# Two fused transformer blocks on one core: the last feed-forward by seven products of 128 columns instead of eight

## The chip, the cores and the metric

One core of a Trainium2 chip (trn2). The metric is the device time of one execution in microseconds (us); lower is better. All arithmetic is float32. TensorE is called PE, VectorE DVE, ScalarE ACT, GpSimd POOL, and the queue that starts DMAs SP.

## What is computed

Two blocks follow each other on 256 tokens of width 1024. The change lies in the last third of block 2, its feed-forward with a gated, short causal convolution (width 2816, so 22 tiles of 128 channels for the gate and 22 for the value):

```python
def conv_ffn(h, w_up, conv_w, conv_b, w_down):
    u = h @ w_up                                  # 256 x 1024 @ 1024 x 5632
    u = lax.conv_general_dilated(u, conv_w[:, None, :], window_strides=(1,),
        padding=[(CONV_W - 1, 0)], dimension_numbers=('NWC', 'WIO', 'NWC'),
        feature_group_count=2 * D_FF_2) + conv_b  # 3 taps
    gate, val = jnp.split(u, 2, axis=-1)
    return (jax.nn.silu(gate) * val) @ w_down     # 256 x 2816 @ 2816 x 1024

x = x + conv_ffn(rms_norm_2(x, norm_ffn[l]), ...)
return rms_norm_2(x, norm_final)
```

## The kernel before, in words

Activations are kept transposed: 128 channels on the partitions, tokens along the free axis, in tiles `xT` (residual), `hT` (normed input), `arena`, `spare`, `aux`, `raw`. Every weight tile is 128x128. They are packed in the order of use (`weight_stream`) into chunks of 16 tiles, 1 MB each, and SP brings them in order into a ring of four chunks; the semaphore `chunks_used` counts the chunks that PE has left, and frees their place. Each engine has its own instruction list, written out by hand, and the engines meet by semaphores only: a PSUM bank has one semaphore for "full" (`finished`) and one for "free" (`taken`). Nearly all DVE instructions wait for the one before them (`did`, with `wait`).

In the feed-forward of block 2, PE makes 44 output tiles on the way up (tile 2i is gate i, tile 2i+1 value i; here "step i" is the pair), each of 8 matmuls of a 128x128 weight by 128x256 activations (`plain`), in one bank of six in turn. The input is `hT` without the scale of the norm; DVE multiplies by it (`rinv`) while it takes a tile out of PSUM (L2396), then does the three taps (L2399, L2401, L2402); ACT does the silu of the gate (L1718); DVE multiplies gate and value into `fhid` (L2406, semaphore `fgate`). The way down (`with_squares("down", ...)`) is 8 output tiles of 22 matmuls of 128x256; DVE adds each to the residual (L2135), ACT squares it, POOL sums the squares, and after the last tile PE, ACT and DVE do the final norm.

Block 1's feed-forward already has another form, on which the prediction draws. A product of 2x2 blocks is done with seven products instead of eight (`PRODUCTS`); in layer l = 1 a block is 128 tokens wide, so each matmul is 128x128 by 128x128. For each group of 16 weight tiles (four in each of four roles; one chunk, here a "quad") `weight_sums(n)` makes three sums of weights and one in place, by 4 DVE instructions on 128x512 (L2019 to L2022); PE needs them from its third product on (semaphore `quad_sums`), and `weight_sums(n + 2)` follows after quad n, since there are two buffers `sums`. Activations need four differences as well: on DVE for the first layer's input, on POOL for the hidden ones (L1770 to L1773, semaphore `hid_forms`). A quad fills 7 x 128 columns, two banks. ACT copies the first product out (`first_product`, L1401), and DVE makes the four result blocks by 7 additions (`combined`, L2043 to L2051), six of which need the quad's end.

Of the kernel before, what the change touches and what calls it, by code (L numbers as in the profile page):

```python
# [27 lines left out]
P = 128  # L28
# [70 lines left out]
def mlp_order(l):  # L99

    halves = 2 if l == 0 else 1
    per = PAIRS1 // halves
    out = []
    for hf in range(halves):
        out += [("m1", hf, p, 0, 1) for p in range(hf * per, hf * per + per)]
        out += [("m2", hf, p, g, per // 4) for p in range(PAIRS2) for g in range(per // 4)]
    return out


def weight_stream():  # L110
# [135 lines left out]
    gemm("xo", "xa_wo_2", 0, D, D)  # L246
    for i in range(FT2):
        for s in range(2):
            for k in range(KD):
                out.append((("up", 0, 2 * i + s, k), "ffn_w_up_2", 0, [(k * P, P, s * DFF2 + i * P, P)]))  # L250
    gemm("down", "ffn_w_down_2", 0, DFF2, D)
# [71 lines left out]
def two_blocks(nc, weights, vectors, table_in, x_in, ctx_in, mem_in, c_in, s5b_in, s5c_in, out):  # L323
# [3 lines left out]
    with ExitStack() as ctx:  # L327
# [71 lines left out]
        quads = [(l,) + step for l in range(LAYERS) for step in mlp_order(l)]  # L399
# [50 lines left out]
        def spage(i):  # L450
# [57 lines left out]
        fc = spflat[:, 2304:2304 + 4 * T].rearrange("p (n t) -> p n t", t=T)  # L508

# [11 lines left out]
                  "pos_loaded", "square_sums", "rv_inverse", "h_half", "h_forms", "quad_sums", "first_product", "hid_forms", "x_next", "xmax", "xprob", "fconv", "fsilu", "fgate", "gains", "conv_first", "result")  # L521
# [13 lines left out]
        def bank(key):  # L535
            return ps[:, plan[key][0], :]
# [45 lines left out]
        def _(pe):  # L582
# [736 lines left out]
        def _(act):  # L1319
# [400 lines left out]
            for n in range(KD):  # L1720
                squares(n, xs, ("down", n))
# [4 lines left out]
        def _(pool):  # L1726
# [77 lines left out]
            for norm in (6, 7, 8):  # L1804
                square_sum(norm, xs)


        @block.vector
        def _(dve):
# [107 lines left out]
            for l in range(LAYERS):  # L1917
# [106 lines left out]
                def combined(l, what, hf, p):  # L2024
# [10 lines left out]
                    if what == "m1":  # L2035
                        q = p - hf * (PAIRS1 // 2)
                        c11, c12 = hid_tile(l, 2 * q)[:, 0:w], hid_tile(l, 2 * q)[:, w:2 * w]
                        c21, c22 = hid_tile(l, 2 * q + 1)[:, 0:w], hid_tile(l, 2 * q + 1)[:, w:2 * w]
                    else:
                        c11, c12, c21, c22 = (scratch(l, 4 + i) for i in range(4))  # L2040
# [10 lines left out]
                    did(tt(c21, u3, product("p4"), ALU.add), key=of("p4"))  # L2051
                    if what == "m2":
# [79 lines left out]
            def residual2(name):  # L2132
                for n in range(KD):
# [255 lines left out]
            did(v.memset(fu[:, :, 0:2], 0.0), "fconv")  # L2389
            for i in range(FT2 + 1):  # L2390
                if i < FT2:
                    for s_ in range(2):
                        m = 2 * i + s_
                        finished(dve, ("up", m))
                        u = fu[:, m % 8, :]
                        did(tt(u[:, 2:T + 2], bank(("up", m))[:, 0:T], rinv[:, xs], ALU.mult), key=("up", m))  # L2396
                        dst = fc[:, m % 4, :]
                        t_ = s_ * FT2 + i
                        did(ts(dst, u[:, 2:T + 2], col("ffn_conv_2", 0, 2 * 2 * FT2 + t_), col("ffn_conv_b_2", 0, t_), ALU.mult,  # L2399
                               ALU.add))  # L2400
                        did(stt(dst, u[:, 1:T + 1], col("ffn_conv_2", 0, 2 * FT2 + t_), dst, ALU.mult, ALU.add))  # L2401
                        did(stt(dst, u[:, 0:T], col("ffn_conv_2", 0, t_), dst, ALU.mult, ALU.add), "fconv")  # L2402
# [4 lines left out]
            residual2("down")  # L2407
# [108 lines left out]
```

## Time and profile before

| | us |
|---|---|
| median of 3 runs | 1827.55 (1825.62 to 1827.57) |
| profiled execution, its own time | 1828.44 |
| its span | 1826.6 |
| PE busy | 1748.8 (96%) |
| DVE busy | 903.4 (49%) |
| ACT busy | 406.7 (22%) |
| POOL busy | 294.9 (16%) |

Busy times are shares of the span; a PE matmul in float32 stands in the trace as two instructions, so "x16" is eight matmuls. Starts are in us from the span's start. Of a group of instructions the trace gives the first start and the time until the last end; for the pitch of back-to-back work starts are compared, since an instruction's own duration overlaps the next.

### The profile page before, as it was taken

The numbers are of one execution on the slowest core, as the hardware profiler recorded it, in microseconds if no ns is written. First come the engines' busy times: TensorE is split into PE (matmuls) and PEld (weight loads), VectorE is DVE, ScalarE is ACT, GpSimd is POOL, SyncE is SP. The second block draws the span as 40 slices with busy tenths as digits, with TensorE's granted clock in tenths as the row PEclk, the third lists the DMA queues.
The fourth block names the chain that finished last, engine by engine and source line by source line (L and its number), as shares of the span: only waits on it lengthen the run. The fifth ranks groups of instructions, "written<-read, shape, count | busy, mean of one in ns | idle before, by whom it ended". The sixth has DMA issues, their size and how long they took to land.

```text
span 1826.6 us, 25990 instructions
## 1 busy us (share of the span) xinstructions
PE 1748.8 (96%) x10484; PEld 1385.8 (76%) x10484; DVE 903.4 (49%) x1740; ACT 406.7 (22%) x773; POOL 294.9 (16%) x305
## 2 busy tenths in 40 slices
PE   7999999899999999899899999999998999999997
PEld 5434454488888888665799998877887787888886
DVE  1147552364576434476378755287831433255511
ACT  1312453222111210226322101323421102100000
POOL 0100262122001211004224201077000000000000
PEclk9999999999999999999999999999999999999999
DMA  7875272232233222330345455334222443344443
GB/s 279 305 307 204 107 276 108 69 116 92 101 130 115 93 73 89 139 138 24 116 144 179 164 165 200 123 137 139 94 71 71 158 144 114 116 148 152 161 142 112
DMA packets 38704, 256.22 MB, mean 140 GB/s; under 512 B 4128, under 2 KB 7328, under 8 KB 9024
## 3 DMA queue, kind: packets, MB, share of 16 engines
q1 hardware_dynamic: 36240, 240.86, 37.6%
q0 software_dynamic: 1776, 9.57, 1.4%
q10 hardware_dynamic: 576, 4.19, 0.5%
q8 instruction: 83, 1.36, 0.3%
q14 instruction: 29, 0.24, 0.0%
HBM read 247.27 MB, written 7.34 MB: 139 GB/s over the span
## 4 chain that ended last, share of the span: by engine, by line
PE 85%; DVE 8%; ACT 3%; DMA 1%; issue 1%; POOL 1%; SPq 0%; ACTq 0%; DVEq 0%; POOLq 0%
PE ps L625 84%; PE ps L825 1%; POOL aux L1751 1%; DMA xT<-x_t 1%; DVE aux L1977 1%; DMA ring<-weights 0%; DVE arena L1978 0%; DVE arena L1979 0%; ACT hT L1393 0%; POOL aux L1734 0%; DVE ring L2020 0%; DVE rinv L1831 0%; DVE aux L1886 0%; DVE aux L1882 0%; DVE aux L1883 0%
## 5 line engine op out<-in xcount | busy, mean ns | idle before, releaser
L625 PE MATMUL ps<-hT,ring 128*128 128x256 f32 (+3 forms) x3184 | 734.4, 389 | 15.6 <-ACT hT L1393 4.7
L625 PEld LDWEIGHTS ps<-hT,ring 128*128 128x128 f32 (+1 forms) x3184 | 569.9, 192 | 169.1 <-issue 103.3
L625 PE MATMUL ps<-arena,ring 128*128 128x256 f32 (+3 forms) x1884 | 380.1, 358 | 5.3 <-DVE arena L1979 3.8
L625 PEld LDWEIGHTS ps<-arena,ring 128*128 128x128 f32 (+1 forms) x1884 | 317.7, 190 | 58.7 <-issue 13.3
L1734 POOL TENSOR_TENSOR aux<-aux 128x256 f32<-128x256 f32 (+1 forms) x46 | 48.9, 1063 | 615.2 <-ACT aux L1328 546.3
L625 PE MATMUL ps<-arena,sums 128*128 128x256 f32 (+1 forms) x768 | 136.5, 327 | 1.3 <-DVE aux L2043 1.3
L625 PEld LDWEIGHTS ps<-arena,sums 128*128 128x128 f32 x768 | 118.2, 191 | 12.3 <-DVE aux L2043 2.5
L1328 ACT ACTIVATE aux<-xT 128x256 f32<-128x256 f32 (+1 forms) x64 | 30.9, 493 | 262.8 <-DVE xT L2141 90.2
L1751 POOL TENSOR_SCALAR aux<-aux,small 128x512 f32<-128x512 f32 (+1 forms) x48 | 71.4, 1494 | 108.1 <-DVE small L1995 107.3
L625 PE MATMUL ps<-hT,sums 128*128 128x128 f32 (+1 forms) x512 | 81.0, 307 | 3.5 <-DVE arena L2043 3.1
L1770 POOL TENSOR_TENSOR arena<-arena 128x256 f32<-128x256 f32 (+1 forms) x32 | 27.0, 845 | 338.4 <-ACT arena L1515 338.4
L625 PEld LDWEIGHTS ps<-hT,sums 128*128 128x128 f32 x512 | 71.6, 196 | 7.9 <-DVE arena L2043 3.5
L1948 DVE SCALAR_TENSOR_TENSOR arena<-arena,vec 128x512 f32<-128x512 f32 (+1 forms) x120 | 73.6, 614 | 3.2
L1514 ACT ACTIVATE arena<-arena 128x1024 f32<-128x1024 f32 (+1 forms) x32 | 27.0, 844 | 211.4 <-DVE arena L2051 211.4
L2019 DVE TENSOR_TENSOR sums<-ring 128x512 f32<-128x512 f32 x64 | 44.3, 692 | 56.4 <-PE ps L625 55.3
L2045 DVE TENSOR_TENSOR aux<-aux,ps 128x256 f32<-128x256 f32 x24 | 10.1, 421 | 107.2 <-PE ps L625 107.0
L625 PE MATMUL ps<-spare,ring 128*128 128x256 f32 x256 | 60.6, 379 | 1.0 <-DVE spare L2083 1.0
L625 PE MATMUL ps<-arena 64*64 64x64 f32 (+3 forms) x1264 | 55.5, 231 | 2.7 <-issue 1.9
L625 PE MATMUL ps<-spare,sums 128*128 128x256 f32 x256 | 57.9, 379 | 0.0
L1988 DVE TENSOR_REDUCE small<-ps 128x1 f32<-128x512 f32 (+1 forms) x48 | 28.9, 602 | 55.6 <-PE ps L625 54.6
L625 PEld LDWEIGHTS ps<-arena 64*64 64x64 f32 (+2 forms) x1264 | 49.7, 140 | 8.6 <-issue 7.2
L2021 DVE TENSOR_TENSOR sums<-ring 128x512 f32<-128x512 f32 x64 | 53.7, 839 | 2.2
(352 smaller groups left out, 1817.7 us busy)
## 6 DMA issues: line engine op xcount, KB each, us to landing
ring<-weights SPq DMA_DIRECT2D x224, 1024.0 KB, 4.9
kept_turns<-aux ACTq DMA_DIRECT2D x4, 1024.0 KB, 5.5
arena<-kept_turns POOLq DMA_DIRECT2D x6, 512.0 KB, 6.6
kept_keys_values<-spare POOLq DMA_DIRECT2D x1, 2048.0 KB, 8.1
arena<-kept_keys_values POOLq DMA_DIRECT2D x1, 2048.0 KB, 9.5
tab<-tables SPq DMA_DIRECT2D x1, 1344.0 KB, 13.7
arena<-mem_t SPq DMA_DIRECT2D x2, 512.0 KB, 5.5
xT<-ctx_t SPq DMA_DIRECT2D x1, 1024.0 KB, 9.2
```

What stands on the lines that cost most here:

```text
L625: ins = nc.tensor.matmul(o_, lhsT, rhs, start=start, stop=stop, skip_group_check=True)
L825: ins = nc.tensor.transpose(o_[:, kt * P:(kt + 1) * P], prob[:, t % 4, kt * P:(kt + 1) * P], table("ident"))
L1328: did(f(sq[:, k, s], xT[:, k, s], ACT.Square), "squares", wait=False)
L1514: did(f(two, two, ACT.Relu))
L1734: did(nc.gpsimd.tensor_tensor(sq[:, 0, s], sq[:, 0, s], sq[:, k, s], ALU.add), "square_sums" if k == SUMMED[norm] - 1 else None)
L1751: did(nc.gpsimd.tensor_scalar(prob[:, t % 4, 0:nk], prob[:, t % 4, 0:nk], small[:, 3, t:t + 1], None, ALU.mult), "prob_ready", wait=False)
L1770: did(nc.gpsimd.tensor_tensor(t1, b12, b11, ALU.subtract))
L1948: did(v.scalar_tensor_tensor(dst, src, w, dst, ALU.mult, ALU.add), name)
L1977: did(v.tensor_tensor(roped[64:96, s], bank(key)[96:128, s], sines[:, s], ALU.mult))
L1988: did(v.reduce_max(small[:, 2, j:j + 1], bank(("s", l, j))[:, 0:nk], AX))
L2019: did(tt(s3, a11, a21, ALU.subtract))
L2021: did(tt(s2, a21, a11, ALU.subtract))
```

## The change

On the way up, steps 0, 1, 2 and every even step stay as they are; steps 3, 5, ..., 21 (ten) become one quad each: rows are the two halves of the 1024 inputs, columns gate i and value i, and the two halves of the tokens are the columns of the activations. On the way down, output tiles 0 to 5 become three pairs, each of three quads (with 4, 4 and 3 rows; the third has four tiles of padding), and tiles 6 and 7 stay plain. What goes with it:

- The scale is applied to the input once (`scaled_forms(0)`, 8 DVE instructions, `h_scaled`), and used from step 3 on; four differences of it are made by `scaled_forms(1)`. From step 3 on the plain tiles are copied out of PSUM by ACT instead of DVE.
- DVE gets `weight_sums` for 19 quads (ten up, nine down) and `combined` for 13 (ten up, three down); ACT 13 `first_product` and 18 tile copies; POOL four differences for each of 11 pairs of hidden tiles.
- The stream of weights is filled up to a whole chunk ahead of the feed-forward; it has 224 chunks before and after.

```diff
+UP_RAW = 3
+UP_SEVEN = tuple(range(UP_RAW, FT2, 2))
+DOWN_PAIRS, DOWN_GROUPS = 3, 3
+def ffn_order():
+    out = [("up", 0, i, 0, 1) for i in UP_SEVEN]
+    return out + [("dn", 0, p, g, DOWN_GROUPS) for p in range(DOWN_PAIRS) for g in range(DOWN_GROUPS)]
+def down_rows(g):
+    return min(4, FT2 // 2 - 4 * g)
...
@@ PE
-            for m in range(2 * FT2):
-                plain("up", 0, m, ("up", m), ready=(lambda k: pe.wait_ge(S["h2_ready"], 2 * KD + k + 1)) if m == 0 else None)
-            with_squares("down", "down", FT2, lambda k: fhid[:, k, :], lambda k: pe.wait_ge(S["fgate"], k + 1), 8)
+            def seven(what, p, g, groups, rows, rhs):
+                n_quad = quad_first[LAYERS, 0, what, p, g]
+                for i, (wf, af) in enumerate(PRODUCTS):
...
+                    for j in range(rows):
...
+                        if i == 2 and j == 0:
+                            pe.wait_ge(S["quad_sums"], n_quad + 1)
+                        mm(bank(key)[:, o:o + P], lhsT, r, g == 0 and o == 0 and j == 0, g == groups - 1 and j == rows - 1,
+                           key if closes and j == rows - 1 else None)
...
+                if p == 0 and form == "t1":
+                    pe.wait_ge(S["hid_forms"], LAYERS * PAIRS1 + kp + 1)
...
+            for i in range(FT2):
+                if i == UP_RAW:
+                    pe.wait_ge(S["h_scaled"], KD)
+                if i in UP_SEVEN:
+                    seven("up", i, 0, 1, 4, lambda form, j: up_act(form, j, i))
+                    continue
+                for m in (2 * i, 2 * i + 1):
+                    plain("up", 0, m, ("up", m), rhs=hs if i < UP_RAW else (lambda k: h_scaled[:, k, :]),
+                          ready=(lambda k: pe.wait_ge(S["h2_ready"], 2 * KD + k + 1)) if m == 0 else None)
+            for p in range(DOWN_PAIRS):
+                for g in range(DOWN_GROUPS):
+                    seven("dn", p, g, DOWN_GROUPS, down_rows(g), lambda form, j: down_act(form, 4 * g + j, p))
+            for n in range(2 * DOWN_PAIRS, KD):
+                plain("down", 0, n, ("down", n), K=FT2, rhs=lambda k: fhid[:, k, :])
+            for n in range(SUMMED[8] - 1, KD):
+                norm_stat_step(("st", 8), 8, n, xs)
@@ ACT
+                if i in UP_SEVEN:
+                    if i > UP_SEVEN[0]:
+                        taken(act, ("up", LAYERS, 0, i - 2, 1))
+                    first_product(LAYERS, "up", 0, i)
+                elif UP_RAW <= i < FT2:
+                    for m in (2 * i, 2 * i + 1):
+                        copied(("up", m), fu[:, m % 8, 2:T + 2])
@@ POOL
+            for kp in range(FT2 // 2):
+                pool.wait_ge(S["fgate"], 2 * kp + 2)
...
+                did(nc.gpsimd.tensor_tensor(t1, b12, b11, ALU.subtract))
+                did(nc.gpsimd.tensor_tensor(t3, b22, b12, ALU.subtract), wait=False)
+                did(nc.gpsimd.tensor_tensor(t2, b22, t1, ALU.subtract))
+                did(nc.gpsimd.tensor_tensor(t4, b21, t2, ALU.subtract), "hid_forms", wait=False)
@@ DVE
             for i in range(FT2 + 1):
+                if i in UP_SEVEN:
+                    combined(LAYERS, "up", 0, i)
                 if i < FT2:
+                    if i + 2 in UP_SEVEN:
+                        weight_sums(quad_first[LAYERS, 0, "up", i + 2, 0])
+                    if i + 2 >= FT2:
+                        weight_sums(down_first + i + 2 - FT2)
                     for s_ in range(2):
                         m = 2 * i + s_
...
+                        if i < UP_RAW:
+                            finished(dve, ("up", m))
+                            did(tt(fu[:, m % 8, 2:T + 2], bank(("up", m))[:, 0:T], rinv[:, xs], ALU.mult), key=("up", m))
+                        elif i not in UP_SEVEN:
+                            taken(dve, ("up", m))
+                        conv_tile(m, i, s_)
                 if i >= 1:
                     dve.wait_ge(S["fsilu"], i)
                     c = 2 * ((i - 1) % 2)
                     did(tt(fhid[:, i - 1, :], fc[:, c, :], fc[:, c + 1, :], ALU.mult), "fgate")
-            residual2("down")
+                scaled_forms(i)
+            n_down = DOWN_PAIRS * DOWN_GROUPS
+            for n in range(n_down):
+                p, g = divmod(n, DOWN_GROUPS)
+                if g == DOWN_GROUPS - 1:
+                    combined(LAYERS, "dn", 0, p)
+                if n + 2 < n_down:
+                    weight_sums(down_first + n + 2)
+            residual2("down", 2 * DOWN_PAIRS)
```

How this stands on two engines follows; line numbers of the changed kernel are its own (L666 is its matmul, L625 before). PE before, from the cross attention's last projection to the end; `hT` is the input on the way up, `arena` the hidden tiles on the way down.

```order
L625 MATMUL ps<-arena,ring 128x256 x64
L625 MATMUL ps<-aux,tab 128x256 x2
L625 MATMUL ps<-hT,ring 128x256 x352
L625 MATMUL ps<-arena,ring 128x256 x176
L625 MATMUL ps<-aux,tab 128x256 x2
```

The two long rows are the 352 and 176 matmuls that the change works on; the `aux,tab` rows are the norms' sums, which stay.

PE of the changed kernel, steps 0 to 4 on the way up (`sums` are the summed weights, `xT` holds the differences of the input):

```order
L666 MATMUL ps<-hT,ring 128x256 x48
L666 MATMUL ps<-hT,ring 128x128 x8
L666 MATMUL ps<-hT,sums 128x128 x4
L666 MATMUL ps<-xT,ring 128x128 x4
L666 MATMUL ps<-xT,sums 128x128 x8
L666 MATMUL ps<-xT,ring 128x128 x4
L666 MATMUL ps<-hT,ring 128x256 x16
```

Of the 352 matmuls of 256 columns on the way up 192 stay, and each of the ten quads puts 28 of 128 columns in the place of 16 of 256. On the way down three times 77 of 128 columns stand for three times 44 of 256.

DVE before, one step on the way up:

```order
L2396 TENSOR_TENSOR spare<-ps,rinv 128x256
L2399 TENSOR_SCALAR spare<-spare,vec 128x256
L2401 SCALAR_TENSOR_TENSOR spare<-spare,vec 128x256
L2402 SCALAR_TENSOR_TENSOR spare<-spare,vec 128x256
L2396 TENSOR_TENSOR spare<-ps,rinv 128x256
L2399 TENSOR_SCALAR spare<-spare,vec 128x256
L2401 SCALAR_TENSOR_TENSOR spare<-spare,vec 128x256
L2402 SCALAR_TENSOR_TENSOR spare<-spare,vec 128x256
L2406 TENSOR_TENSOR arena<-spare 128x256
```

DVE takes each tile out of PSUM itself here, with the scale.

DVE of the changed kernel, the start of step 3, which the seven tap and gate instructions of the step follow (L2542 to L2544 twice, L2566):

```order
L2172 TENSOR_TENSOR spare<-raw,ps 128x128
L2174 TENSOR_TENSOR raw<-raw,ps 128x128
L2175 TENSOR_TENSOR raw<-raw,ps 128x128
L2176 TENSOR_TENSOR raw<-raw,ps 128x128
L2177 TENSOR_TENSOR spare<-raw,ps 128x128
L2178 TENSOR_TENSOR spare<-raw,ps 128x128
L2180 TENSOR_TENSOR spare<-raw,ps 128x128
L2145 TENSOR_TENSOR sums<-ring 128x512
L2146 TENSOR_TENSOR ring<-ring 128x512
L2147 TENSOR_TENSOR sums<-ring 128x512
L2148 TENSOR_TENSOR sums<-ring,sums 128x512
```

The two multiplications by `rinv` are gone from every step from 3 on, and a quad's step has seven additions and four weight sums in front of its taps.

## Rows read from the trace of the kernel before

**Rows 1.** The page: busy time of each engine, and the chain that ended last.

```profile
PE 1748.8 (96%) x10484; PEld 1385.8 (76%) x10484; DVE 903.4 (49%) x1740; ACT 406.7 (22%) x773; POOL 294.9 (16%) x305
...
PE 85%; DVE 8%; ACT 3%; DMA 1%; issue 1%; POOL 1%; SPq 0%; ACTq 0%; DVEq 0%; POOLq 0%
```

**Rows 2.** The chain from 1500 us on: start, us, what.

```profile
1585.54 228.63 PE ps L625 x1058
```

**Rows 3.** Timeline, way up: start, us, what; first and last tile's L2396.

```profile
1586.08 20.24 PE L625 MATMUL ps<-hT,ring 128*128 128x256 f32 x93
...
1589.80 0.43 DVE L2396 TENSOR_TENSOR spare<-ps,rinv 128x256 f32<-128x256 f32 x1 [1.12 <-PE ps L625]
...
1738.29 0.43 DVE L2396 TENSOR_TENSOR spare<-ps,rinv 128x256 f32<-128x256 f32 x1 [1.54 <-PE ps L625]
```

**Rows 4.** Timeline, way down: the second and the seventh tile's addition.

```profile
1757.22 0.42 DVE L2135 TENSOR_TENSOR xT<-ps,xT 128x256 f32<-128x256 f32 x1 [9.00 <-PE ps L625]
...
1804.70 0.42 DVE L2135 TENSOR_TENSOR xT<-ps,xT 128x256 f32<-128x256 f32 x1 [9.07 <-PE ps L625]
```

**Rows 5.** Timeline of PE, block 1's quads in layer 1.

```profile
922.38 1.95 PE L625 MATMUL ps<-hT,sums 128*128 128x128 f32 x16
...
955.44 2.84 PE L625 MATMUL ps<-hT,ring 128*128 128x128 f32 x24
...
1116.24 1.95 PE L625 MATMUL ps<-arena,sums 128*128 128x128 f32 x16
```

**Rows 6.** Timeline of DVE, one tile and the gate on the way up.

```profile
1655.41 0.42 DVE L2396 TENSOR_TENSOR spare<-ps,rinv 128x256 f32<-128x256 f32 x1 [1.54 <-PE ps L625]
1655.87 0.41 DVE L2399 TENSOR_SCALAR spare<-spare,vec 128x256 f32<-128x256 f32 x1
1656.32 0.48 DVE L2401 SCALAR_TENSOR_TENSOR spare<-spare,vec 128x256 f32<-128x256 f32 x1
1656.84 0.48 DVE L2402 SCALAR_TENSOR_TENSOR spare<-spare,vec 128x256 f32<-128x256 f32 x1
1657.36 0.42 DVE L2406 TENSOR_TENSOR arena<-spare 128x256 f32<-128x256 f32 x1
```

**Rows 7.** Timeline of DVE, block 1's quad: additions, weight sums, next quad's first addition.

```profile
956.60 0.29 DVE L2045 TENSOR_TENSOR raw<-raw,ps 128x128 f32<-128x128 f32 x1 [0.89 <-PE ps L625]
...
958.53 0.69 DVE L2019 TENSOR_TENSOR sums<-ring 128x512 f32<-128x512 f32 x1
...
959.98 0.92 DVE L2021 TENSOR_TENSOR sums<-ring 128x512 f32<-128x512 f32 x1
960.93 0.83 DVE L2022 TENSOR_TENSOR sums<-ring,sums 128x512 f32<-128x512 f32 x1
961.69 0.27 DVE L2043 TENSOR_TENSOR arena<-raw,ps 128x128 f32<-128x128 f32 x1
```

**Rows 8.** Timeline of DVE: weight sums beside a POOL sum of squares, and alone.

```profile
1073.34 1.64 DVE L2021 TENSOR_TENSOR sums<-ring 128x512 f32<-128x512 f32 x1
1075.02 1.64 DVE L2022 TENSOR_TENSOR sums<-ring,sums 128x512 f32<-128x512 f32 x1
1076.58 0.68 DVE L2019 TENSOR_TENSOR sums<-ring 128x512 f32<-128x512 f32 x1
...
1078.75 0.69 DVE L2022 TENSOR_TENSOR sums<-ring,sums 128x512 f32<-128x512 f32 x1
```

**Rows 9.** Timeline of POOL: block 1's differences, and a sum of squares.

```profile
959.90 0.46 POOL L1770 TENSOR_TENSOR arena<-arena 128x128 f32<-128x128 f32 x1 [3.54 <-ACT arena L1515]
...
962.16 0.46 POOL L1773 TENSOR_TENSOR arena<-arena 128x128 f32<-128x128 f32 x1
...
1073.02 3.08 POOL L1734 TENSOR_TENSOR aux<-aux 128x512 f32<-128x512 f32 x2 [22.16 <-ACT aux L1524]
```

**Rows 10.** Timeline: eight unchained DVE instructions of 128x256.

```profile
1818.15 3.26 DVE L2411 SCALAR_TENSOR_TENSOR xT<-xT,vec,rinv 128x256 f32<-128x256 f32 x8
```

**Rows 11.** DMA issues of 1585 to 1815 us: count, KB each, us to landing.

```profile
ring<-weights SPq DMA_DIRECT2D x31, 1024.0 KB, 4.9
```

More of the change, by code:

```diff
@@ L246, in weight_stream @@
     gemm("xo", "xa_wo_2", 0, D, D)
+    whole()
     for i in range(FT2):
+        if i in UP_SEVEN:
+            for role in range(4):
+                for j in range(4):
+                    r, c = j + 4 * (role % 2), (role // 2) * DFF2 + i * P
+                    out.append((("up", LAYERS, 0, i, 0, role, j), "ffn_w_up_2", 0, [(r * P, P, c, P)]))
+            continue
         for s in range(2):
@@ L250, in weight_stream @@
                 out.append((("up", 0, 2 * i + s, k), "ffn_w_up_2", 0, [(k * P, P, s * DFF2 + i * P, P)]))
-    gemm("down", "ffn_w_down_2", 0, DFF2, D)
+    for p in range(DOWN_PAIRS):
+        for g in range(DOWN_GROUPS):
+            for role in range(4):
+                for j in range(4):
+                    if j >= down_rows(g):
+                        out.append((("pad", len(out)), None, 0, []))
+                        continue
+                    r, c = 2 * (4 * g + j) + role % 2, 2 * p + role // 2
+                    out.append((("dn", LAYERS, 0, p, g, role, j), "ffn_w_down_2", 0, [(r * P, P, c * P, P)]))
+    for n in range(2 * DOWN_PAIRS, KD):
+        for k in range(FT2):
+            out.append((("down", 0, n, k), "ffn_w_down_2", 0, [(k * P, P, n * P, P)]))
     while len(out) % (TILES_PER_CHUNK * SLOTS):
@@ L397, in two_blocks @@
         cs = rawf[:, 0:KD * CS_WIDE].rearrange("p (k c) -> p k c", c=CS_WIDE)
-        quads = [(l,) + step for l in range(LAYERS) for step in mlp_order(l)]
+        quads = [(l,) + step for l in range(LAYERS) for step in mlp_order(l)] + [(LAYERS,) + step for step in ffn_order()]
         quad_chunk = [at[(what, l, hf, p, g, 0, 0)] // TILES_PER_CHUNK for l, what, hf, p, g, _ in quads]
@@ L1718, in _, with squares_of_down @@
                     did(f(fc[:, c, :], fc[:, c, :], ACT.Silu), "fsilu", wait=False)
-            table_of(ACT.Sqrt)
-            for n in range(KD):
+                if i in UP_SEVEN:
[5 more added lines that the diff above has]
+                        copied(("up", m), fu[:, m % 8, 2:T + 2])
+            table_of(ACT.Sqrt)
+            def squares_of_down(n):
+                act.wait_ge(S["x_next"], (LAYERS + 1) * KD + n + 1)
+                squares(n, xs)
+            taken(act, ("up", LAYERS, 0, UP_SEVEN[-1], 1))
+            for p in range(DOWN_PAIRS):
+                if p:
+                    taken(act, ("dn", LAYERS, 0, p - 1, 1))
+                    squares_of_down(2 * p - 2)
+                    squares_of_down(2 * p - 1)
+                first_product(LAYERS, "dn", 0, p)
+            for n in range(2 * DOWN_PAIRS - 2, 2 * DOWN_PAIRS):
+                squares_of_down(n)
+            for n in range(2 * DOWN_PAIRS, KD):
                 squares(n, xs, ("down", n))
@@ L2051, in combined @@
                     did(tt(c21, u3, product("p4"), ALU.add), key=of("p4"))
+                    if what == "dn":
+                        for i in range(2):
+                            n = 2 * p + i
+                            c_ = auxf[:, 6144 + 2 * i * w:6144 + 2 * (i + 1) * w]
+                            did(tt(xT[:, n, xs], c_, xT[:, n, xs], ALU.add), "x_next", wait=False)
                     if what == "m2":
@@ L2130, in _, with residual2 @@
                 did(stt(xT[:, k, xs], xT[:, k, xs], col("final_norm_g", 0, k), rinv[:, xs], ALU.mult, ALU.mult))
-            def residual2(name):
-                for n in range(KD):
+            def residual2(name, n0):
+                for n in range(n0, KD):
                     finished(dve, (name, n))
@@ L2389, in _, with scaled_forms @@
             did(v.memset(fu[:, :, 0:2], 0.0), "fconv")
+            def scaled_forms(i):
+                if i == 0:
+                    for k in range(KD):
+                        did(tt(h_scaled[:, k, :], hT[:, k, xs], rinv[:, xs], ALU.mult), "h_scaled", wait=k == KD - 1)
+                elif i == 1:
+                    q11, q12, q21, q22 = (h_scaled[:, 4 * r:4 * r + 4, c * P:(c + 1) * P].rearrange("p (a b) t -> p a b t", b=2)
+                                          for r in range(2) for c in range(2))
+                    t1, t3, t2, t4 = (up_form(f) for f in range(4))
+                    did(tt(t1, q12, q11, ALU.subtract), "up_forms")
+                    did(tt(t3, q22, q12, ALU.subtract), "up_forms")
+                    did(tt(t2, q22, t1, ALU.subtract), "up_forms")
+                    did(tt(t4, q21, t2, ALU.subtract), "up_forms")
@@ L2395, in _ @@
[L2395 to L2401, printed above, removed]
```

55 lines of the change are left out of this document (51 added, 4 removed).

## The prediction

> **What bounds the kernel now.** I read the page first: PE is busy 96% of the span, and 85% of the chain that ended last is PE [rows 1]. Then the chain itself around the feed-forward of block 2: from 1585.54 us it is one piece of PE work, 228.63 us long, of 1058 instructions, with no wait in it [rows 2]. The reader should take from this that the feed-forward is PE from end to end, and that only fewer or shorter matmuls can shorten it, as long as DVE, ACT, POOL and the DMAs keep up. The last thing I read is how close they come.
>
> **What the change does to PE.** The price of a plain matmul comes from starts that lie far apart. On the way up, the first tile is taken out at 1589.80 and the 44th at 1738.29, 43 tiles later [rows 3]: 148.49 / 43 = 3.453 us a tile, 0.2158 us for each of its 16 instructions. On the way down five tiles take 1804.70 - 1757.22 = 47.48 us [rows 4], 9.496 us each, 0.2158 us for each of 44 instructions. The price of the new shape is in the trace too, since block 1 runs it: the same place in the quad stands at 922.38 and, 31 quads later, at 1116.24 [rows 5], so 193.86 / 31 = 6.254 us a quad, 0.1117 us for each of 56 instructions, with PE never waiting in between. Half the columns cost 52% of the time, and seven products instead of eight still win:
>
> - Up: ten quads, each 6.254 us in place of two tiles, 6.907 us. Saved 0.653 x 10 = 6.5 us.
> - Down: a pair is 77 matmuls, 154 instructions, 154 x 0.1117 = 17.20 us, in place of 2 x 9.496 = 18.99 us. Saved 1.79 x 3 = 5.4 us.
>
> Together 11.9 us of PE time, all of it on the path. The end is as before: tiles 6 and 7 are plain, the last squares and the norm follow the eighth tile in the same order, and the sum of squares on POOL gets its parts earlier or at the same distance from the end.
>
> Here a rule of the Trainium skill speaks against the change. The rows have shown that a 128-column instruction costs 0.1117 us against 0.2158 for 256 columns. The page "TensorE: Matmul & The Clock Gate", section "Back-to-back issue gap", says that in a stream of weight loads and matmuls the spacing at 128 columns is about 81 ns where the columns alone would take 56, a factor of 1.45. By that factor the sum would come out on the other side (rival 4); by the row it is 11.9 us saved.
>
> **What DVE has to do, on the way up.** This is the cover on which the sum rests. One tile costs DVE 0.46 us to take out (1655.41 to 1655.87) and 1.49 us for the taps (1655.87 to 1657.36); gate times value is 0.46 [rows 6]. In a quad, six additions run from 956.60 to 958.53, 1.93 us, and the seventh is 0.32; the four weight sums run from 958.53 to 961.69, 3.16 us, beside POOL's differences [rows 7, 9], or 2.9 us alone (1076.58 to 1078.75 + 0.69) [rows 8]. From step 3 on the taking out is ACT's, which is busy 22% now and gets some 30 short copies [rows 1]. A quad step and a plain step together then cost DVE 4 x 1.49 + 2 x 0.46 + 2.25 + 2.90 = 12.03 us (12.3 beside POOL), and PE 6.25 + 6.91 = 13.16 us. DVE is over 90% full, but not late. The order inside also fits. Call E the end of quad i on PE; DVE sees it about 0.27 us later (quad end near 956.33, since the last 8 of the row's group at 955.44 are 0.89 us, and the addition at 956.60 [rows 5, 7]). The sums for quad i+2 are ready at E + 0.27 + 1.93 + 2.9 = 5.1; PE wants them at its third product, E + 6.91 + 16 x 0.1117 = 8.7. Slack 3.6 us. The banks allow more: six in turn, two a step.
>
> **The start.** Steps 0 to 2 put more on DVE: 8 multiplications, 3.3 us by the nearest row of the same size [rows 10], weight sums 2.9, four differences of 128x512, 2.9 by the same pitch. With 3 x (2 x 1.95 + 0.46) that is 22.2 us from 1589.80, minus the first 0.46; DVE is at step 3 by about 1612, and quad 3 ends at 1586.08 + 20.7 + 6.25 = 1613.0 [rows 3]. The scaled input is there at some 1599, wanted at 1606.8; the differences by 1608.7, the first wanted at 1609.5. The first is ready 2 us before the last. No wait, or a few tenths.
>
> **The turn from up to down** is where I see the one late term. Steps 20 and 21 both carry weight sums. Counted from the end of quad 19: additions, sums and taps of step 19 end at 8.5; step 20 with its sums at 14.9; step 21, whose quad ended at 13.16, at 23.5 with the gate of step 20, and the last gate at 23.9. That is 10.8 us after the way up has ended. Only then DVE makes the sums of the third quad down: ready at 13.7 if alone. PE reaches their use at 2 x 6.254 + 12 x 0.1117 = 13.85. POOL's differences of the last pair start at the same moment, 2.7 us long [rows 9], wanted at about 14.9; they slow the sums, as in block 1 (0.92 and 0.83 instead of 0.69 [rows 7]), or at worst as beside a sum of squares (1.64 [rows 8]). So the wait is between nothing and 2 us or so; I take 0.4, by the nearer row, with all four instructions slowed as those two were. After it the sums are two quads ahead again: each is made right after the quad two before, and needs at most 1.93 + 1 + 2.9 us of the 6.
>
> **DMAs.** A chunk is asked for when the chunk four before is left, and lands in 4.9 us [rows 11], while three more last at least 17 us. Hidden; the padded chunks have 4.7 us of PE work each, and come every third only. POOL's 44 differences, ACT's copies: hidden, as their readers come later than the next step.
>
> **Sum.** 11.9 - 0.4 = 11.5 us. Against the profiled execution's own time, 1828.44, that is 1816.9; it lies 0.9 above the median of the runs, 1827.55, and against that I predict **1816.0 us**. A measurement here can tell about 0.2% from no change, 3.7 us.
>
> **The rivals.**
>
> 1. *DVE late, a little* (chance 0.12). Instructions queue worse than I add up: the first quad waits for its forms, each turn of DVE costs 0.1 more, or the sums at the turn to down meet POOL at the 1.64 us rate. For it: DVE has 1.1 us to spare in 13.2, and the turn is on the edge. Against it: in block 1 the same DVE code never made PE wait. Price 1.5 to 5 us: 1817.5 to 1821.
> 2. *DVE becomes the bound and the kernel gets slower* (0.03). One mechanism, on the way up: if POOL's differences ran beside all four weight sums at the rate of 1.64 us, a pair of steps would cost DVE 12.03 + 4 x 0.95 = 15.8, and PE would wait 2.7 us in each of nine or ten, some 24 us, less the 3.6 of slack: 20 lost, 8.5 net, 1836. It decides from a DVE pair of 13.16 + (11.9 + 3.6) / 10 = 14.7 us on. Against it: POOL's four take 2.7 us of 13, and by the order they start 1.4 us before a quad's end, beside additions that read PSUM, which took 0.29 whatever POOL did.
> 3. *Nothing comes of it* (0.04): some wait I don't see (a bank, a chunk, a semaphore order) takes back 8 us or more, within 0.2% of before: 1824 to 1831.
> 4. *The narrow matmul is paid at the rule's factor* (0.01). Quads would need 1.45 x 0.1079 = 0.156 us for each of 560 + 462 = 1022 instructions, 160 us, for 584 x 0.2158 = 126 us saved: 34 us slower, 1861. The rows of block 1 speak against it at 0.1117: same shapes, same ring, same sums.
>
> **How the numbers follow.** The forecast, 11.9 less up to 1.5 us, has 0.80. The range leaves out rivals 2 to 4 and the far end of 1: from 1814.2 (all 11.9, and a median 1.5 us lower, which is how the runs before scatter) to 1820. Faster by over 0.2%: 0.80 + 0.12 and a little of 3, 0.93; within 0.2%: 0.03; slower: 0.04.
>
> **What would show it.** PE: quads on the way up 6.25 us apart within their 13.16 us pairs, the piece of PE in the chain about 217 us instead of 228.6, DVE busy near 12 us in 13 on the way up with most of its idle time ended by PE; weight sums of 0.69 us. In the turn to down: a PE wait of up to 1 us for weight sums at the third quad. Wrong would be: PE waiting in every second step of the way up, weight sums of over 1 us each, quads spaced above 6.3 us without a wait, or a lower granted clock after a wait.

## The result, and the profile after

| | before | changed |
|---|---|---|
| median, us | 1826.59 (4 runs, 1824.73 to 1827.57) | 1810.76 (4 runs, 1810.49 to 1815.88) |
| profiled execution, us | 1828.44 | 1815.88 |
| its mean granted clock | 0.989 | 0.988 |

The ratio is 0.9921 with a 95% interval of 0.9906 to 0.9937: 15.8 us less by the medians, between 11.5 and 17.2 by the interval. Forecast were 1816.0 and a range from 1814.2. The direction was right, the median fell 3.4 us below the range. The three runs beside the profiled one took 1810.49 to 1810.82, at a mean granted clock of 0.992 instead of 0.988. So there are two things to explain: what the change did, and where some 5 us between executions of one kernel come from.

The chain of waits of the changed kernel, from 1500 us on (start, us, what):

```profile
1584.91 216.72 PE ps L666 x1496
```

This answers to [rows 2]: 228.63 us have become 216.72, which is 11.91 less, and the forecast of PE's time was 11.9. It is still one piece with no wait in it. It begins 0.6 us earlier than before, though the engines run the same instructions up to there.

PE on the way up and at the turn to down, by its timeline (start, us, engine, line, what):

```profile
1660.59 1.06 PE L666 MATMUL ps<-hT,sums 128*128 128x128 f32 x8
...
1673.75 1.06 PE L666 MATMUL ps<-hT,sums 128*128 128x128 f32 x8
...
1730.85 1.95 PE L666 MATMUL ps<-arena,ring 128*128 128x128 f32 x16
...
1742.47 2.40 PE L666 MATMUL ps<-arena,ring 128*128 128x128 f32 x20
1744.70 0.85 PE L666 MATMUL ps<-arena,sums 128*128 128x128 f32 x6
```

The same place in two quads lies 13.16 us apart, as worked out from [rows 3, 5]: a quad of 6.25 and two tiles of 6.91. The way up ends at 1730.85; the third quad down uses its sums at 1744.70, with no idle time in front.

DVE in one quad step, and at the turn; brackets give the idle time before an instruction and what ended it:

```profile
1665.33 0.29 DVE L2174 TENSOR_TENSOR raw<-raw,ps 128x128 f32<-128x128 f32 x1 [1.27 <-PE ps L666]
...
1667.26 0.69 DVE L2145 TENSOR_TENSOR sums<-ring 128x512 f32<-128x512 f32 x1
...
1669.43 0.69 DVE L2148 TENSOR_TENSOR sums<-ring,sums 128x512 f32<-128x512 f32 x1
1670.04 0.41 DVE L2542 TENSOR_SCALAR spare<-spare,vec 128x256 f32<-128x256 f32 x1
...
1740.35 0.89 DVE L2566 TENSOR_TENSOR arena<-spare 128x256 f32<-128x256 f32 x2
1741.27 0.69 DVE L2145 TENSOR_TENSOR sums<-ring 128x512 f32<-128x512 f32 x1
1742.00 0.83 DVE L2146 TENSOR_TENSOR ring<-ring 128x512 f32<-128x512 f32 x1
1742.86 0.83 DVE L2147 TENSOR_TENSOR sums<-ring 128x512 f32<-128x512 f32 x1
1743.73 0.83 DVE L2148 TENSOR_TENSOR sums<-ring,sums 128x512 f32<-128x512 f32 x1
```

DVE stands idle for 1.27 us in each pair of steps, waiting for PE and not the other way round; the forecast said 13.16 - 12.03 = 1.13. At the turn the sums of the third quad end at 1743.73 + 0.83 = 1744.56, and PE takes them at 1744.70. The cover held with 0.14 us to spare.

POOL's four differences, on the way up and at the turn:

```profile
1676.96 0.46 POOL L1927 TENSOR_TENSOR arena<-arena 128x128 f32<-128x128 f32 x1 [11.22 <-DVE arena L2566]
...
1678.44 0.46 POOL L1930 TENSOR_TENSOR arena<-arena 128x128 f32<-128x128 f32 x1
...
1732.38 0.45 POOL L1927 TENSOR_TENSOR arena<-arena 128x128 f32<-128x128 f32 x1 [14.00 <-DVE arena L2566]
...
1741.32 0.96 POOL L1927 TENSOR_TENSOR arena<-arena 128x128 f32<-128x128 f32 x1 [7.00 <-DVE arena L2566]
...
1744.09 0.78 POOL L1930 TENSOR_TENSOR arena<-arena 128x128 f32<-128x128 f32 x1
```

On the way up they fall for the most part into the 1.27 us in which DVE stands idle, and take 1.9 us in all. At 1732.38 they run wholly beside DVE's additions out of PSUM, and take 1.9 us there too, while the additions keep their 0.29; beside DVE's weight sums (two inputs from SBUF) they take 3.6, and the sums take 0.83 instead of 0.69 each. That is the meeting that [rows 7, 9] had shown in block 1.

### The profile page after: what moved, and what is told of

The parts are those of the page before. It is cut to its first block, busy times and chain, and to the rows that moved or that the text cites. A ratio compares the mean times of both kernels' runs of the same rounds, so it can differ in the third digit from the quotient of the medians.

```text
span 1814.1 us, 27151 instructions
## 1 busy us (share of the span) xinstructions
PE 1736.9 (96%) x10922; PEld 1390.2 (77%) x10922; DVE 971.7 (54%) x1881; ACT 415.1 (23%) x804; POOL 316.1 (17%) x349
## 4 chain that ended last, share of the span: by engine, by line
PE 85%; DVE 8%; ACT 2%; DMA 2%; issue 1%; POOL 1%; SPq 0%; ACTq 0%; DVEq 0%; POOLq 0%
PE ps L666 84%; PE ps L866 1%; DMA ring<-weights 1%; POOL aux L1867 1%; DMA xT<-x_t 1%; DVE aux L2103 1%; DVE arena L2104 0%; DVE arena L2105 0%; ACT hT L1489 0%; POOL aux L1850 0%; DVE ring L2146 0%; DVE aux L2012 0%; DVE aux L2008 0%; DVE aux L2010 0%; DVE aux L2013 0%
## 5 line engine op out<-in xcount | busy, mean ns | idle before, releaser
L666 PE MATMUL ps<-hT,ring 128*128 128x256 f32 (+3 forms) x3024 | 684.8, 384 | 15.3 <-ACT hT L1489 4.7
L666 PEld LDWEIGHTS ps<-hT,ring 128*128 128x128 f32 (+1 forms) x3024 | 528.4, 193 | 160.0 <-issue 102.8
L666 PE MATMUL ps<-arena,ring 128*128 128x256 f32 (+3 forms) x1884 | 355.6, 344 | 5.3 <-DVE arena L2105 3.8
L666 PEld LDWEIGHTS ps<-arena,ring 128*128 128x128 f32 (+1 forms) x1884 | 298.7, 191 | 51.6 <-issue 13.3
L666 PE MATMUL ps<-arena,sums 128*128 128x128 f32 (+1 forms) x966 | 161.6, 317 | 1.3 <-DVE aux L2172 1.3
L666 PEld LDWEIGHTS ps<-arena,sums 128*128 128x128 f32 x966 | 141.8, 191 | 12.2 <-DVE aux L2172 2.5
L666 PE MATMUL ps<-hT,sums 128*128 128x128 f32 (+1 forms) x592 | 91.5, 303 | 3.5 <-DVE arena L2172 3.1
L2145 DVE TENSOR_TENSOR sums<-ring 128x512 f32<-128x512 f32 x83 | 57.7, 695 | 60.8 <-PE ps L666 59.2
L666 PEld LDWEIGHTS ps<-hT,sums 128*128 128x128 f32 x592 | 81.3, 196 | 7.9 <-DVE arena L2172 3.5
L2147 DVE TENSOR_TENSOR sums<-ring 128x512 f32<-128x512 f32 x83 | 67.4, 812 | 2.8
L2148 DVE TENSOR_TENSOR sums<-ring,sums 128x512 f32<-128x512 f32 x83 | 61.7, 743 | 2.8
L2146 DVE TENSOR_TENSOR ring<-ring 128x512 f32<-128x512 f32 x83 | 61.5, 741 | 2.8
L666 PE MATMUL ps<-spare,ring 128*128 128x256 f32 x256 | 60.6, 380 | 1.1 <-DVE spare L2217 1.1
L666 PE MATMUL ps<-arena 64*64 64x64 f32 (+3 forms) x1264 | 55.5, 231 | 2.7 <-issue 1.9
## 6 DMA issues: line engine op xcount, KB each, us to landing
tab<-tables SPq DMA_DIRECT2D x1, 1344.0 KB, 13.5
```

What stands on the lines that cost most here:

```text
L666: ins = nc.tensor.matmul(o_, lhsT, rhs, start=start, stop=stop, skip_group_check=True)
L2145: did(tt(s3, a11, a21, ALU.subtract))
L2146: did(tt(a21, a21, a22, ALU.add))
L2147: did(tt(s2, a21, a11, ALU.subtract))
L2148: did(tt(s4, a12, s2, ALU.subtract), "quad_sums", wait=False)
```

## The experiments

### The changed kernel again, and each half alone

`after_again` is the changed kernel. `up_only` has the quads on the way up alone, and POOL makes no differences of hidden tiles:

```diff
-DOWN_PAIRS, DOWN_GROUPS = 3, 3
+DOWN_PAIRS, DOWN_GROUPS = 0, 3
```

Only the line that decides is shown; the rest of the edit follows from it. `down_only` has those on the way down alone, with the scale applied tile by tile as before:

```diff
-UP_RAW = 3
+UP_RAW = 22
...
-                scaled_forms(i)
```

> The changed kernel once more. Its profiled execution took 1815.9 us, as forecast (the PE piece of the feed-forward 216.7 us against 228.6, 11.9 less), but three of its four runs took 1810.5 to 1810.8, at a mean granted clock of 0.992 instead of 0.988. Theory A: the 5 us come and go with the granted clock of stages ahead of the feed-forward, by execution, and not with the change: then repeated executions of this kernel and of the one before both scatter over some 5 us in steps, with the clock figure going along, and the difference of like with like is 11.5 to 12.5 us. Theory B: the change itself takes about 16 us off in most executions: then this kernel stays near 1810.7 and the one before near 1826.5, in nearly all executions, 15 to 16.5 apart.

> Seven products on the way up only; all eight tiles down are plain, and POOL makes no differences of hidden tiles. By the price of the instructions in block 1 this is 6.5 us less than before in the PE piece of the feed-forward (222.1 us), with no wait of PE. Theory A: the runs lie at 1820 to 1821, or some 5 below that where the clock is granted earlier, in the same share of executions as any other kernel. Theory B (a fixed further gain of the change): the further 4 to 5 us show here in all executions if they belong to the way up (1815 to 1816), and in none if they belong to the way down.

> Seven products on the way down only, for tiles 0 to 5; all 44 tiles up are plain, with the scale applied as they are taken out. By the price of the instructions this is 5.4 us less than before in the PE piece (223.2 us); DVE still makes the first weight sums in steps 20 and 21, so a wait at the third quad of up to 1 us would be seen here or nowhere. Theory A: 1821 to 1822, or some 5 below by the clock. Theory B: 1816 to 1817 in all executions if the further gain belongs to the way down, 1821 to 1822 in all if it doesn't.

Measured in one set: before 1827.38 (9 runs), `after_again` 1814.45 (5 runs, 1812.09 to 1819.56; ratio 0.9937, 0.9924 to 0.9951), `up_only` 1820.11 (5; 0.9957, 0.9944 to 0.9971), `down_only` 1818.96 (5; 0.9964, 0.9950 to 0.9977). The long piece of the chain in each, in this order:

```profile
1581.12 216.71 PE ps L666 x1496
```

```profile
1584.54 222.10 PE ps L666 x1298
```

```profile
1580.11 223.24 PE ps L666 x1256
```

Against 228.63 these are 11.92, 6.53 and 5.39 us, where 11.9, 6.5 and 5.4 had been worked out from block 1's quads. The halves of the piece add up, and neither has a wait. The medians of the runs don't add up: 7.3 and 8.4 us apart, 12.9 together; and where `down_only` was expected at 1821 to 1822 or some 5 lower, its runs lie anywhere from 1817.57 to 1824.04. The scatter in this is the subject of the next section. What varies from profile to profile is the start of the piece: 1585.54, 1584.91, 1581.12, 1584.54, 1580.11, whatever the kernel. So the further 5 us don't belong to either half; they arise before the piece begins. And the first set's 1810.7 was not the changed kernel's usual time: here it took 1814.45, with one run of 1819.56.

### Where the 5 us are

The stretches of 750 to 775 us and of 350 to 372 us of PE, by the windows view (stretch: its length, busy time of PE, PE's weight loads, DVE, ACT and POOL with the count of instructions, then PE's granted clock, the DMA share and GB/s). First the changed kernel's first profile, then the one of `after_again`:

```profile
350.00:372.00 22.00, 16.22 (x65) 12.72 (x65) 16.20 (x20) 10.84 (x19) 0.00 (x0) 0.84 0.10 42
750.00:775.00 25.00, 19.84 (x84) 13.37 (x82) 14.26 (x30) 10.41 (x20) 0.00 (x0) 0.86 0.43 168
```

```profile
350.00:372.00 22.00, 15.15 (x58) 10.44 (x51) 14.56 (x16) 11.36 (x20) 0.00 (x0) 0.84 0.14 48
750.00:775.00 25.00, 19.72 (x99) 12.92 (x98) 14.26 (x30) 10.69 (x21) 0.00 (x0) 1.00 0.42 168
```

In two-microsecond windows the granted clock is either 1.00 or 0.50, or between them where it changes within one; 2.4 or 1.2 GHz. In the first profile it is 0.50 about 764 to 771 us, where PE stood still for 3.3 us until a chunk of weights had landed, and again about 846 to 849 us; in the second profile, of the same program, both are missing. At 356 us, after 4.7 us without work, and at 913 us, after 3.6 us, both have it. PE was active ahead of each of these gaps. What the half clock costs shows in the matmuls behind the gap at 764 us, here in the first profile and in `after_again`:

```profile
765.27 9.94 PE L666 MATMUL ps<-hT,ring 128*128 128x256 f32 x32 [3.31 <-DMA ring<-weights]
```

```profile
765.64 7.14 PE L666 MATMUL ps<-hT,ring 128*128 128x256 f32 x32 [3.43 <-DMA ring<-weights]
```

The same 32 instructions take 2.8 us longer where the clock is halved.

The same can be read from all profiles. Up to the feed-forward of block 2 the kernels without dummy matmuls (next section) run the same instructions. Summed over windows of the traces, this is about the time that each spent at half the clock before its long piece began, with the start of the piece:

| profile | us at half the clock | piece starts, us |
|---|---|---|
| before | 34 | 1585.54 |
| changed, first | 34 | 1584.91 |
| `up_only` | 34 | 1584.54 |
| `dve_plus3` | 31 | 1583.85 |
| `after_third` | 24 | 1581.27 |
| `after_again` | 24 | 1581.12 |
| `down_only` | 21 | 1580.11 |
| `dve_plus1` | 21 | 1579.40 |
| `up_every` | 17 | 1578.94 |

A straight line, 1572.3 us and 0.37 us for each us at half the clock, meets all nine starts within 0.6 us, whichever kernel it is. So what moves the start in these profiles is the half clock, and not the change.

### Keeping PE busy in three gaps

```diff
+            def keep_busy(o_, n):
+                for _ in range(n):
+                    nc.tensor.matmul(o_[:, :], ones, table("cn"), start=True, stop=True, skip_group_check=True)
...
                     o_ = open_bank(key)
+                    if l == 1 and i == 0:
+                        keep_busy(o_, 4)
...
                             open_bank(key)
+                            if what == "m1" and hf == 0 and p == 0 and i == 0:
+                                keep_busy(bank(key), 5 if l == 0 else 4)
```

`warm` is the changed kernel with this, `before_warm` the kernel before with the same.

> The changed kernel with dummy matmuls (128x512 of constant tables, into a bank that the next real product clears) in three places where PE stands still for 3.5 to 4.7 us ahead of the feed-forward of block 2: before block 1's feed-forward in both layers (5 and 4 of them) and before the input projection of layer 1 (4). In the traces the granted clock falls to half right after these and stays there for 4 to 7 us of matmuls, in some executions and not in others (at 764 us in two traces of the changed forms, not in two more). Theory A (the scatter of about 5 us between executions of one kernel, and the 5 us by which the changed kernel's first median went beyond the forecast, are this clock): the half clock is gone at these places, the mean granted clock is 0.994 or more, the runs lie at 1805 to 1809 and scatter less. Rival (the scatter is something else, the DMAs or the start): the clock figures rise but the times don't, 1811 to 1816 as for the changed kernel. Block 2's PE piece is 216.7 either way.

> The kernel before with the same dummy matmuls as warm, in the same three places. With the clock held in both, the change should be seen without the scatter. Theory (the change is worth the 11.9 us of its PE piece, and the clock is worth the same to both kernels): 1819.0 to 1821.5, mean granted clock 0.994 or more, 11.5 to 12.5 us over warm, 6 to 8 below the kernel before; PE piece of the feed-forward 228.6. Rival (the change is worth 16 us, and the first measurement was right): some 1824, 16 over warm.

> warm once more, beside before_warm: 1807.5 to 1809, most executions within 1.5 us of each other. If the first five were luck: 1811 to 1815 like the changed kernel.

> The changed kernel a third time, beside the other two. Theory: median 1812 to 1816, single executions from 1810 to 1820 with the clock between 0.992 and 0.987, 12 to 14 below the kernel before. Rival: 1810.7 as in the first measurement.

| | median, us | runs | lowest to highest | mean clock, by run |
|---|---|---|---|---|
| before (all later sets) | 1826.86 | 41 | 1820.10 to 1830.72 | 0.988 to 0.993 |
| changed (all sets) | 1812.77 | 15 | 1810.49 to 1819.56 | 0.987 to 0.992 |
| `before_warm` | 1821.48 | 12 | 1819.40 to 1825.06 | 0.993 to 0.996 |
| `warm`, `warm_again` | 1807.87 | 11 | 1807.34 to 1813.02 | 0.993 to 0.996 |

`warm` has a ratio of 0.9900 to before (0.9881 to 0.9918), `warm_again` 0.9911 (0.9895 to 0.9927), `before_warm` 0.9975 (0.9964 to 0.9985), `after_third` 0.9930 (0.9914 to 0.9946; median 1812.49). The dummy matmuls and what follows them in `warm`, by PE's timeline (L685 are the dummies), and the same stretches as above:

```profile
760.48 3.70 PE L685 MATMUL ps<-tab 128*128 128x512 f32 x8
764.02 7.07 PE L666 MATMUL ps<-hT,ring 128*128 128x256 f32 x32
...
905.89 3.60 PE L685 MATMUL ps<-tab 128*128 128x512 f32 x8
909.58 3.93 PE L666 MATMUL ps<-hT,ring 128*128 128x128 f32 x16
```

```profile
350.00:372.00 22.00, 19.35 (x67) 11.29 (x67) 16.15 (x19) 10.84 (x19) 0.00 (x0) 0.92 0.10 42
750.00:775.00 25.00, 23.15 (x107) 14.40 (x106) 14.25 (x30) 10.69 (x21) 0.00 (x0) 1.00 0.50 189
```

In this profile the half clock is gone at two of the three places, and in the first stretch it is shorter and comes later, behind another wait (0.92 instead of 0.84). `warm` and `warm_again` have 7 us at half the clock ahead of the piece, `before_warm` 10 us. The forecast of 1805 to 1809 held for both medians, 1807.79 and 1808.69, and the feed-forward's piece is as before the edit, 216.71 us. So a part of the scatter is shown to be this clock: filling the gaps takes some 4 to 5 us off either kernel (3.8 and 4.2 against the changed kernel and the one before within the last set, 4.9 and 5.4 over all runs).

Not all that was expected came. The single runs still lie up to 5.7 us apart, where `warm_again` was to keep most within 1.5. `before_warm` gained 4.2 us against the kernel before in its own set (2.7 to 6.6 by the interval) where 6 to 8 were expected, and lies 13.6 us over the warm kernel where 11.5 to 12.5 were. What decides in a given execution whether the clock falls in a gap was not tried. And with the dummies the pieces start some 1.7 us (`warm`, `warm_again`) and 3.5 us (`before_warm`) above the line of the last section; the next paragraphs account for a part of the difference between them, the 1.7 us common to them stay open.

Sorted by the clock figure, executions of like clock can be compared, mean of each: at 0.992 the kernel before took 1822.7 (5 runs) and the changed 1810.7 (4); at 0.991, 1824.8 (8) and 1812.0 (3); at 0.990, 1826.9 (5) and 1813.8 (3); at 0.989, 1828.3 (16) and 1815.5 (2); at 0.988, 1830.5 (3) and 1815.8 (2). That is 12.0 to 14.7 us for the change, most often some 13, where 11.5 to 12.5 had been expected, and about 1.7 us for each 0.001 of clock. The clock figure isn't quite the same thing in both: it also counts a stretch at half the clock behind the piece, where PE has nothing left to do, and that is 7.2 us long in the profile of before and 8.9 in three of the changed kernel. By an estimate from these figures the comparison flatters the change by 0.8 us.

Over all runs the means are 1826.3 (41) and 1813.5 (15), 12.8 us apart, and 1821.6 (12) and 1809.1 (11), 12.5 apart, for the warm pair; with a standard error of 0.8 either difference is uncertain by some 1.6 us. I count 11.9 of it as shown, by the piece, and the rest is not clear of the noise. The profiles of `before_warm` and `warm` show of what kind it is. First two lines of `before_warm`, then one of `warm`:

```profile
103.31 7.11 PE L625 MATMUL ps<-hT,ring 128*128 128x512 f32 x16 [0.93 <-DMA ring<-weights]
...
198.22 5.29 PE L625 MATMUL ps<-ring,arena 128*128 128x512 f32 x8 [1.04 <-DVE arena L1987]
```

```profile
197.57 3.70 PE L666 MATMUL ps<-ring,arena 128*128 128x512 f32 x8 [1.04 <-DVE arena L2113]
```

The piece of `before_warm` starts 3.0 us later than that of `warm` (1579.58 and 1576.59). Of these, 2.9 have come together by 240 us, ahead of the first dummy matmul and far ahead of the change: a wait of 0.93 us for weights that `warm` doesn't have, and a stretch at half the clock, in which the eight instructions shown take 1.6 us longer. The changed kernel without dummies has such a wait for weights too, of 0.4, 0.6 and 1.5 us in its three profiles.

### How much room DVE leaves

Both kernels add instructions of 128x512 behind the weight sums of each of the ten quad steps, 0.7 us each, whose result nobody uses; shown is `dve_plus1`, and `dve_plus3` has `range(3)`:

```diff
+                    if i in UP_SEVEN:
+                        for e in range(1):
+                            did(tt(auxf[:, 4096:4608], auxf[:, 4608:5120], auxf[:, 5120:5632], ALU.add))
```

> The changed kernel with one more DVE instruction of 128x512 (0.73 us with its wait) behind the weight sums of each of the ten quad steps; its result is not used. The changed kernel's trace shows DVE idle 1.27 us in each pair of steps and the sums of the third quad down ready 0.14 us before PE uses them. Theory A (DVE is a cover with that much room): nothing on the way up, and one wait of about 0.6 us at the third quad down: PE piece of the feed-forward 217.3 us instead of 216.7. Rival (DVE time is paid on the way up already, or the turn has more room than that): 10 x 0.73 = 7.3 us more, or 216.7 unchanged.

> The same with three such instructions in each quad step, 2.2 us. Theory A: a pair of steps costs DVE 14.1 us for 13.16 of PE, 0.9 too much; the room of 3.6 us in the weight sums lasts four pairs, then PE waits some 0.9 us in each of the last four, some 2 us at the second and 3.5 at the third quad down: PE piece 225 to 227 us, 9 over the changed kernel, most of the gain gone. Rival (no such room: every us of DVE over the 13.16 is paid at once): 9 to 10 us on the way up alone and over 230 in all. Rival (banks and buffers hide more): under 220.

`dve_plus1` took 1811.34 us (4 runs; 0.9920, 0.9893 to 0.9946), `dve_plus3` 1827.80 (10 runs; 1.0000, 0.9986 to 1.0014), with before at 1827.25 in this set. From the start of the piece to the last tile, read as in the changed kernel, the feed-forward took 1.5 and 13.5 us more. (The 1.5 can't be seen in the times of the runs: the median of `dve_plus1` even lies below the changed kernel's 1812.77.) Who waited for whom on PE, 1585 to 1850 us (waits in total, times, longest), first `dve_plus1`, then `dve_plus3`:

```profile
PE ps L666 <- DVE sums L2148: 1.2, 1, 1.2
```

```profile
PE ps L666 <- DVE sums L2148: 8.7, 7, 2.2
PE ps L666 <- DVE arena L2569: 0.8, 1, 0.8
```

With one instruction more there is one new wait, where it was expected, at the third quad down; the way up lost nothing. It is 1.2 us and not 0.6 because the stretch from step 19 to the turn is one in which DVE never idles, and it holds two of the added instructions, not one: 2 x 0.7 - 0.14 = 1.3. With three more, the sixth quad on the way up is the first to be late, by 0.13 us, the seventh waits 0.67, and then 13.16 becomes 14.1 per pair:

```profile
1672.82 1.16 PE L666 MATMUL ps<-hT,sums 128*128 128x128 f32 x8
...
1686.91 1.16 PE L666 MATMUL ps<-hT,sums 128*128 128x128 f32 x8 [0.67 <-DVE sums L2148]
...
1737.67 1.16 PE L666 MATMUL ps<-arena,sums 128*128 128x128 f32 x8 [1.87 <-DVE sums L2148]
...
1746.13 1.16 PE L666 MATMUL ps<-arena,sums 128*128 128x128 f32 x8 [1.95 <-DVE sums L2148]
...
1755.39 0.94 PE L666 MATMUL ps<-arena,sums 128*128 128x128 f32 x6 [2.15 <-DVE sums L2148]
1756.16 1.33 PE L666 MATMUL ps<-arena,ring 128*128 128x128 f32 x6
1757.29 2.68 PE L666 MATMUL ps<-arena,sums 128*128 128x128 f32 x12
```

The mechanism is as expected, a reserve that is used up over several pairs and then paid in full; the price was put at 9 us and came out at 13.5. Three things were missing. Down, waits were expected at the second and third quad; the first waits too, 1.87 us, and once PE waits for a hidden tile (`arena`, 0.8). Each wait costs more than the idle time in the trace (14.09 - 13.16 = 0.93 us for 0.67 idle): back to back, eight instructions that are 1.06 us long start 0.89 apart, and this overlap of 0.17 is lost at a wait, and the first eight behind it take 1.16 instead of 1.06. And after the waits at the turn PE ran at the lower clock for some 3 us (0.58 and 0.56 granted from 1756 to 1760 us; 12 instructions in 2.68 us, which take 1.50 elsewhere). All of the change's gain is gone.

### Every step a quad

```diff
-UP_SEVEN = tuple(range(UP_RAW, FT2, 2))
+UP_SEVEN = tuple(range(UP_RAW, FT2))
...
-                        taken(act, ("up", LAYERS, 0, i - 2, 1))
+                        taken(act, ("up", LAYERS, 0, i - 1, 1))
```

> Every step from 3 on the way up as a quad, 19 instead of 10. By PE's price alone this would be 9 x 0.65 = 5.9 us less than the changed kernel, 210.8 us. By DVE's count a quad step costs it 8.5 us where PE needs 6.25, so from the first few steps on the steps come 8.5 us apart and PE waits 2.2 us in each: 18 x 2.25 = 40, less 3.6 of room, less the 5.9: PE piece 245 to 252 us, the kernel 30 to 35 us slower than the changed one and some 20 slower than before. This is the rival of the prediction in which DVE becomes the bound.

1846.88 us (4 runs; 1.0111, 1.0090 to 1.0133): 19.6 slower than before. From the start of the piece to the last tile it took 251.3 us on the scale on which the changed kernel takes 216.7. PE's waits:

```profile
PE ps L666 <- DVE sums L2148: 24.1, 19, 2.0
```

The steps themselves, the same place in four of them:

```profile
1698.44 1.16 PE L666 MATMUL ps<-hT,sums 128*128 128x128 f32 x8 [1.96 <-DVE sums L2148]
...
1706.90 2.00 PE L666 MATMUL ps<-hT,sums 128*128 128x128 f32 x8 [1.95 <-DVE sums L2148]
...
1715.37 1.16 PE L666 MATMUL ps<-hT,sums 128*128 128x128 f32 x8 [0.31 <-DVE sums L2148]
...
1723.83 1.87 PE L666 MATMUL ps<-hT,sums 128*128 128x128 f32 x8 [1.95 <-DVE sums L2148]
```

DVE is the bound here, as in rival 2 of the prediction, though by more quads and not by POOL: fewer matmul columns and a slower kernel, since every quad step costs DVE 8.47 us where PE needs 6.25; from the fourth quad on PE's steps keep this distance to the end of the way up. By the pitch that makes some 35 of the 40 us over PE's own 210.8, and three waits on the way down make the rest; 245 to 252 us had been expected. The waits in the trace add up to 24.1 only, for two reasons: the overlap lost at each, as above, and stretches at half the clock between them (the kernel's mean clock was 0.984 to 0.986), in which PE needs longer and so waits 0.31 us instead of 1.95. Those cost nothing here: 1706.90, 1715.37 and 1723.83 lie 8.47 us apart all the same. That only every second step is a quad is what makes the change pay.

## Why the prediction was right or wrong

- *PE's saving, 6.5 + 5.4 = 11.9 us.* Right, 11.91 in the profile, 6.53 and 5.39 apart. The price came from the same shape in the same program.
- *The factor of 1.45 for 128 columns* (rival 4). The Trainium skill, page "TensorE: Matmul & The Clock Gate", section "Back-to-back issue gap", gives 81 ns measured where its formula without weight loads gives 56. Here the quads run at 0.1117 us an instruction as in block 1, 4% over half of a 256-column one, so the trace disagrees for float32.
- *DVE's 12.03 us in 13.16.* Right: 11.89 by the idle time of 1.27. POOL's differences met no weight sum on the way up and took 1.9 us, not 2.7.
- *The wait at the turn, 0.4 us.* Mis-sized: none. DVE is through with the way up 10.4 us after PE, not 10.8, and the sums take 3.3 us; they are there 0.14 us before their use. `dve_plus1` showed the place to be right.
- *The sum, 11.9 - 0.4, against the profiled execution: 1816.9.* It took 1815.88: 1828.44 less the 11.91 of the piece and 0.6 of its earlier start.
- *From there to the median of the runs, and its range.* This is the step that failed. The prediction took 0.9 us off for the way from the profiled execution to the median, and let the low end of the range lie 1.5 us below the full gain, "which is how the runs before scatter". That was read from three runs, 1825.62 to 1827.57. The runs showed in its place: forty-one later executions of the same kernel lie between 1820.10 and 1830.72, and the changed kernel's fifteen between 1810.49 and 1819.56, with a median of 1812.77, which is also below the range. The cause is ahead of the feed-forward, in how much of the time there falls to the half clock: 34 us in the profiles of both kernels from which the sum was made and checked, 17 to 34 over the nine profiles, at 0.37 us each, which is 6 us. The profile of before showed a clock of 0.989, and I did not ask what it would be in another execution.
- *The 15.8 us of the first measurement* were luck as a size: three of its four executions of the changed kernel are at the top of the clock's scatter, 0.992, while the four of before lie about their usual median (1826.59 against 1826.86). Over all runs the means are 12.5 to 12.8 us apart.

## What to carry to other kernels

A form that saves multiplications pays by what it costs the other engines: here it saves 11.9 us at one quad in two steps, and at one in each the kernel is 20 us slower than before. The room is counted per repeating unit (13.16 us of PE against 11.9 of DVE) and at the one place where units crowd, the turn. A forecast of a time needs the scatter of the kernel it starts from: where the mean granted clock is under 1, look where the clock falls, and whether it must; where PE stood still for 3 to 5 us ahead of a product, four or five dummy matmuls in each of three such gaps gave 4 to 5 us to either kernel here, and the changed kernel with them, 1807.87 us, beats both.

## What was not expected of the hardware

One program, executed again, ran PE at half the clock behind a gap of 3.3 us in one execution and not in another, and with the mean clock its time moved by some 10 us of 1827. A short wait cost PE more than its idle time in the trace, 0.93 us for 0.67. And where PE waits in every step for another engine, the half clock cost nothing: the steps stayed 8.47 us apart.
